# One-hot gate products of a PEER layer: two fp32 one-hot matrices replaced by one 256-column rounded-format pass per token

## What was changed

The first and second one-hot matrices are now built by one VectorE instruction for four tokens, without the gate, in the rounded format fp32r. ScalarE multiplies the first one-hot by the two halves of the gate (a rounded part and the rest), which gives 256 columns a token. TensorE does one fp32r matmul of 256 columns a token in place of one fp32 matmul of 128 columns, which appears as two passes. VectorE adds the two halves from PSUM into the table with a `tensor_reduce` over two elements. A turn is four tokens instead of eight, so there are 32 turns in place of 16; they follow four of every five parts from step 20 on, and the one-hot matrices are prepared four turns ahead. The one-hot buffers take 12,288 floats a partition in place of 8,192, over the memory that later holds the returned activations.

```diff
@@ -60,12 +60,13 @@
 STEPS = NE // CHUNK
 OT = 4
 OB = 8
-TT = 8
 KEPT = 3
 AHEAD = 4
 TURN_AFTER = 18
 SPREAD_FROM = 20
-SPREAD_LEAD = 0
+SPREAD_LEAD = 4
+TURNS = P // OT
+GROUP_TURNS = 16 // OT
 RESTS = 10
 ZEROS = 256
 FILLS = 4
@@ -195,6 +196,13 @@
 EMPTIED = emptied()
 
 
+def spread_turn(j, u):
+
+    at = (j - SPREAD_FROM) * PARTS + u
+    turn = at - at // 5
+    return turn if at >= 0 and at % 5 < 4 and turn < TURNS else None
+
+
 class Chain:
 
 
@@ -244,6 +252,7 @@
         posi = sb("posi", [P, NB], I32)
         posf = sb("posf", [P, NB])
         st = sb("st", [P, 10, 16])
+        gateT_hi = sb("gateT_hi", [P, P], F32R)
         cbias = sb("cbias", [P, 2, 2])
         w2 = sb("w2", [P, 2, 2, HD])
         b2 = sb("b2", [1, 2, HD])
@@ -261,6 +270,8 @@
         with ExitStack() as peer_only:
             a_hi = peer_only.enter_context(nc.sbuf_tensor("a_hi", [P, 4, T], F32R))
             a_lo = peer_only.enter_context(nc.sbuf_tensor("a_lo", [P, 4, T], F32R))
+            with ExitStack() as onehot_only:
+                onehot = onehot_only.enter_context(nc.sbuf_tensor("onehot", [P, OB, OT, 3, NKEY], F32R))
             peer_arena = peer_only.enter_context(nc.sbuf_tensor("peer_arena", [P, 14336], F32))
         arena = sb("arena", [P, 16384])
         ps = ctx.enter_context(nc.psum_tensor("ps", [P, 8, 512], F32))
@@ -301,7 +312,6 @@
         h_flat = h_tok[:, :, :].rearrange("p b n -> p (b n)")
         h_full = h_flat.rearrange("p (k t) -> p k t", k=KC)
         qryT = peer_arena[:, 0:16 * T].rearrange("p (c t) -> p c t", c=16)
-        onehot = peer_arena[:, 0:8192].rearrange("p (s k t n) -> p s k t n", k=2, s=OB, t=OT)
         score = peer_arena[:, 4096:8192].rearrange("p (b h n) -> p b h n", b=NB, h=PH)
         gates_in = peer_arena[:, 4096:8192].rearrange("p (s b n) -> p s b n", s=2, b=NB)
         keys = peer_arena[:, 10240:12288].rearrange("p (c n) -> p c n", n=NKEY)
@@ -321,7 +331,8 @@
         gate_of = late[:, 0:256].rearrange("p (b h k) -> p b h k", b=NB, h=PH)
         place_of = late[:, 256:384].bitcast(U32).rearrange("p (h k) -> p h k", h=PH)
         chosen = late[:, 384:896].rearrange("p (k b h n) -> p k b h n", k=2, b=NB, h=PH)
-        selT = late[:, 896:1280].rearrange("p (k t) -> p k t", k=3)
+        selT = late[:, 896:1152].rearrange("p (k t) -> p k t", k=2)
+        gateT_lo = late[:, 1152:1280]
         gates_first = nc.dram_tensor("gates_of_first", (P // 16, P, NKEY * 16), F32, kind="Internal").ap()
         gates_second = nc.dram_tensor("gates_of_second", (NE * P, 1), F32, kind="Internal").ap()
         acts_dram = nc.dram_tensor("acts_by_expert", (STEPS, P, EF * T), F32, kind="Internal").ap()
@@ -373,7 +384,7 @@
         names = """silu_c h_scaled ada_summed ada_used mod_taken mod_ready gate_out sumsq var std h_ready h_turned h_split tr_done tr_copied_act tr_copied_dve angles trig_ready
         rot_ready ret_scores ret_decayed ret_y ret_y_out ret_gate var_s std_s sbq_ready sb_z sb_exp sb_L sb_ls sb_cum
         sb_logw sb_w sb_y sb_y_out y_ready x1_ready sub_done sub_out
-        tr_hi a_hi_ready a_lo_ready score_max exp_done sel_ready sel_turned onehot_ready onehot_used spread_out weighed x2_ready
+        tr_hi a_hi_ready a_lo_ready score_max exp_done sel_ready sel_turned onehot_equal onehot_ready onehot_used spread_out weighed x2_ready
         zero_ready zrms zstd kv_ready kv_copied blk_ready hdn_raw_out hdn_turned hdn_out kcmp kvar kstd kcn_ready vcmp_out kct_copied
         s_done s_max p_ready pt_done pt_out o_done o_out cs_done c_max c_exp c_ready c_tr c_out co_done
         u_ready u_zeros u_stored u_shifted conv_out u2_ready x_out stored choose0 choose1""".split()
@@ -860,13 +871,13 @@
 
                 if turn >= 2:
                     pe.wait_ge(S["spread_out"], turn - 1)
-                for q in (2 * turn, 2 * turn + 1):
-                    pe.wait_ge(S["onehot_ready"], q + 1)
-                    for t in range(OT):
-                        at = (4 + 2 * (turn % 2)) * 512 + (q % 2 * OT + t) * NKEY
-                        mm = pe.matmul(psf[:, at:at + NKEY], onehot[:, q % OB, 1, t, :], onehot[:, q % OB, 0, t, :],
-                                       start=True, stop=True)
-                    mm.then_inc(S["onehot_used"], 1)
+                pe.wait_ge(S["onehot_ready"], turn + 1)
+                for t in range(OT):
+                    at = (4 + 2 * (turn % 2)) * 512 + t * 2 * NKEY
+                    token = onehot[:, turn % OB, t]
+                    mm = pe.matmul(psf[:, at:at + 2 * NKEY], token[:, 2, :], token[:, 0:2, :].rearrange("p k n -> p (k n)"),
+                                   start=True, stop=True)
+                mm.then_inc(S["onehot_used"], 1)
 
             for j in range(TURN_AFTER + 1, STEPS):
                 n = NTH["dn", j]
@@ -874,11 +885,11 @@
                 for u in range(PARTS):
                     split_landed(n, u)
                     column_part(bank, u)
-                    turn = (j - SPREAD_FROM) * PARTS + u + SPREAD_LEAD
-                    if 0 <= turn < P // TT:
+                    turn = spread_turn(j, u)
+                    if turn is not None:
                         spread_products(turn)
 
-            pe.wait_ge(S["spread_out"], P // TT)
+            pe.wait_ge(S["spread_out"], TURNS)
             for j in range(STEPS):
                 for u in range(PARTS):
                     pe.wait_ge(S["a_lo_ready"], j * PARTS + u + 1)
@@ -1253,22 +1264,19 @@
                 act.wait_ge(emptied_by["act"], emptied_count("dn", j))
                 act.dma_start(acts_dram[j], acts_out[j % KEPT]).then_inc(acts_stored[j % KEPT], 16)
 
-            def take_spread(turn):
-
-                group, e = turn // 2, turn % 2
-                u = group % 2
-                if turn == 0:
-                    act.wait_ge(gates_zeroed, 16 * FILLS)
-                if e == 0 and group >= 2:
-                    act.wait_ge(gates_stored[u], 16 * (group // 2))
-                act.wait_ge(S["onehot_used"], 2 * turn + 2)
-                at = (4 + 2 * e) * 512
-                act.copy(spread[u][:, :, e * TT:(e + 1) * TT],
-                         psf[:, at:at + TT * NKEY].rearrange("p (t n) -> p n t", n=NKEY)).then_inc(S["spread_out"], 1)
+            def weigh_onehots(q):
+
+                act.wait_ge(S["onehot_equal"], q + 1)
+                for t in range(OT):
+                    token, at = onehot[:, q % OB, t], q * OT + t
+                    act.activation(token[:, 1, :], token[:, 0, :].bitcast(F32), ACT.Copy, scale=gateT_lo[:, at:at + 1])
+                    ins = act.activation(token[:, 0, :], token[:, 0, :].bitcast(F32), ACT.Copy,
+                                         scale=gateT_hi[:, at:at + 1].bitcast(F32))
+                ins.then_inc(S["onehot_ready"], 1)
 
             def store_spread(group):
 
-                act.wait_ge(S["spread_out"], 2 * group + 2)
+                act.wait_ge(S["spread_out"], GROUP_TURNS * (group + 1))
                 act.dma_start(gates_first[group],
                               spread[group % 2].rearrange("p n t -> p (n t)")).then_inc(gates_stored[group % 2], 16)
 
@@ -1287,13 +1295,16 @@
                     part = SPLIT_BEFORE[NTH["dn", j]] + PARTS + u - FIRST_REST
                     if part % RESTS == 1 and 1 <= part // RESTS <= PH:
                         gate_exp(part // RESTS - 1)
-                    turn = (j - SPREAD_FROM) * PARTS + u + SPREAD_LEAD
-                    if 0 <= turn < P // TT:
-                        if turn >= 2 and turn % 2 == 0:
-                            store_spread(turn // 2 - 1)
-                        take_spread(turn)
-                    elif turn == P // TT:
-                        store_spread(turn // 2 - 1)
+                    if j == SPREAD_FROM - 1:
+                        weigh_onehots(u)
+                    turn = spread_turn(j, u)
+                    if turn is not None:
+                        if turn + SPREAD_LEAD < TURNS:
+                            weigh_onehots(turn + SPREAD_LEAD)
+                        if turn % GROUP_TURNS == 1 and turn > 1:
+                            store_spread(turn // GROUP_TURNS - 1)
+                        if turn == TURNS - 1:
+                            store_spread(turn // GROUP_TURNS)
                 down_gelu(j)
                 if j == 0:
                     take_scores(3)
@@ -1880,19 +1891,41 @@
             for u in range(PARTS):
                 next_rest()
             dve.wait_ge(S["sel_turned"], 1)
-            own(dve.tensor_copy(selT.rearrange("p k t -> p (k t)"), ps[:, 4, 0:3 * P]))
-
-            for q in range(P // OT):
-                if q % 2 == 0:
+            dve.tensor_copy(selT.rearrange("p k t -> p (k t)"), ps[:, 4, 0:2 * P])
+            own(dve.tensor_copy(gateT_hi[:, :], ps[:, 4, 2 * P:3 * P]))
+            own(dve.tensor_tensor(gateT_lo, ps[:, 4, 2 * P:3 * P], gateT_hi[:, :], ALU.subtract))
+
+            def equal_onehots(q):
+
```

(36 more changed lines are left out.)

## The computation

```python
def peer(h, w_query, sub_keys, expert_down, expert_up):   # h (1, 256, 1024)
    qry = (ht @ w_query).reshape(T, PEER_HEADS, 2, PEER_HALF)
    sub_scores = jnp.einsum('thpc,hpkc->thpk', qry, sub_keys)
    top_s, top_i = lax.top_k(sub_scores, K)                # K = 16, of 128 keys per half
    cand_s = top_s[:, :, 0, :, None] + top_s[:, :, 1, None, :]
    cand_id = top_i[:, :, 0, :, None] * N_KEYS + top_i[:, :, 1, None, :]
    best_s, best_c = lax.top_k(cand_s.reshape(T, PEER_HEADS, K * K), K)
    expert_id = jnp.take_along_axis(cand_id.reshape(T, PEER_HEADS, K * K), best_c, axis=-1)
    gate = jax.nn.softmax(best_s, axis=-1)
    ...
    def block(args):
        xb, ib, gb = args
        u = expert_down[ib]
        a = jnp.einsum('pd,ped->pe', xb, u)
        act = jax.nn.gelu(a, approximate=False) * gb
        v = expert_up[ib]
        return jnp.einsum('pe,ped->pd', act, v)
```

## Where the time went without the edit

| | before |
|---|---|
| median of three runs, us | 1410.16 (1405.48 to 1416.42) |
| profiled execution: its time, us | 1411.99 |
| profiled execution: span, us | 1410.2 |
| TensorE matmuls busy | 1307.7 us (93%) |
| VectorE busy | 989.1 us (70%) |
| ScalarE busy | 663.0 us (47%) |
| GpSimd busy | 284.6 us (20%) |
| chain that ended last, by engine | PE 88%, DVE 7%, DMA 2% |
| of it, the one-hot products (L867) | 2% |
| L867 matmuls, one record per pass | 256, from 535.9 to 607.5 us |

### One profiled run, no edit

The page is one execution under the profiler, slowest core; times in us unless marked ns, Lnnn a source line. Parts: engine busy times, 40 slices in busy tenths (PEclk is TensorE's granted clock), DMA queues, the critical chain, the costliest instruction groups (busy, mean ns, idle before and its releaser), DMA issues.

```text
span 1410.2 us, 20140 instructions
## 1 busy us (share of the span) xinstructions
PE 1307.7 (93%) x8154; PEld 1157.0 (82%) x8154; DVE 989.1 (70%) x1886; ACT 663.0 (47%) x862; POOL 284.6 (20%) x162
## 2 busy tenths in 40 slices
PE   3587988899999999999999999999979996999998
PEld 3476755899999999999988888888867685898987
DVE  5888754779999989954567676677765555555554
ACT  1346223245555654544554544545444464454543
POOL 0005000007887667772000000000000013000000
PEclk8789889899999999999999999999989997999999
DMA  9763633787877786887988787887743521455542
GB/s 344 246 230 115 222 134 119 251 304 222 254 247 231 244 256 175 270 295 255 361 313 284 271 311 281 284 285 275 268 151 138 192 99 66 143 189 206 180 179 90
DMA packets 143366, 316.61 MB, mean 225 GB/s; under 512 B 24347, under 2 KB 70684, under 8 KB 137898
## 3 DMA queue, kind: packets, MB, share of 16 engines
q1 hardware_dynamic: 106570, 264.92, 52.7%
q10 hardware_dynamic: 14016, 33.56, 6.3%
q0 software_dynamic: 22688, 16.86, 6.3%
HBM read 280.11 MB, written 35.20 MB: 224 GB/s over the span
## 4 chain that ended last, share of the span: by engine, by line
PE 88%; DVE 7%; DMA 2%; issue 1%; ACT 1%; SPq 1%; DVEq 0%; ACTq 0%
PE ps L643 11%; PE ps L644 11%; PE ps L645 11%; PE ps L657 10%; PE ps L656 10%; PE ps L655 10%; PE ps L621 4%; PE ps L623 4%; PE ps L622 3%; PE ps L867 2%; DMA arena<-in_ada_w 2%; PE ps L702 1%; PE ps L600 1%; DVE pages L1605 1%; PE ps L916 1%
## 5 line engine op out<-in xcount | busy, mean ns | idle before, releaser
L1529 DVE TENSOR_TENSOR w_lo<-wring,w_hi 128x1024 fp32r<-128x1024 f32 (+1 forms) x404 | 489.0, 1217 | 246.7 <-ACT w_hi L1118 242.9
L1118 ACT CAST w_hi<-wring 128x1024 fp32r<-128x1024 f32 (+1 forms) x404 | 420.6, 1045 | 348.7 <-PE ps L645 206.7
L643 PE MATMUL ps<-hT_hi,w_hi 128*128 128x256 f32 x1376 | 383.7, 279 | 5.3 <-DVE hT_lo L1554 5.3
L644 PE MATMUL ps<-hT_lo,w_hi 128*128 128x256 f32 x1376 | 381.7, 277 | 0.0
L645 PE MATMUL ps<-hT_hi,w_lo 128*128 128x256 f32 x1376 | 381.7, 277 | 0.0
L1481 POOL DMA_INDIRECT gates_of_second<-late x128 | 240.7, 1880 | 139.2 <-DVEq L1829 59.0
L643 PEld LDWEIGHTS ps<-hT_hi,w_hi 128*128 128x128 f32 x1376 | 259.6, 189 | 6.3 <-DVE hT_lo L1554 5.5
L645 PEld LDWEIGHTS ps<-hT_hi,w_lo 128*128 128x128 f32 x1376 | 259.6, 189 | 0.0
L644 PEld LDWEIGHTS ps<-hT_lo,w_hi 128*128 128x128 f32 x1376 | 259.1, 188 | 0.3
L657 PE MATMUL ps<-w_hi,a_lo 128*128 128x512 f32 x640 | 252.2, 394 | 0.0
L656 PE MATMUL ps<-w_lo,a_hi 128*128 128x512 f32 x640 | 251.0, 392 | 0.0
(11 more groups left out here) (300 smaller groups left out, 1315.6 us busy)
## 6 DMA issues: line engine op xcount, KB each, us to landing
wring<-in_peer_down SPq DMA_DIRECT2D x32, 2048.0 KB, 8.4
wring<-in_peer_up SPq DMA_DIRECT2D x32, 2048.0 KB, 7.8
wring<-in_w_in SPq DMA_DIRECT2D x12, 2048.0 KB, 8.2
pages<-in_ada_w POOLq DMA_DIRECT2D x8, 2048.0 KB, 8.5
acts_by_expert<-pages ACTq DMA_DIRECT2D x32, 512.0 KB, 4.5
peer_arena<-acts_by_expert SPq DMA_DIRECT2D x32, 512.0 KB, 8.6
wring<-in_w_up SPq DMA_DIRECT2D x8, 2048.0 KB, 8.7
wring<-in_w_down SPq DMA_DIRECT2D x8, 2048.0 KB, 9.2
```

What stands on the lines that cost most here:

```text
L643: pe.matmul(o, hi[:, k, :], hT_hi[:, k, :], start=(k == 0), stop=False)
L644: pe.matmul(o, hi[:, k, :], hT_lo[:, k, :], start=False, stop=False)
L1118: act.copy(split_part(kind, w_hi, u, width(kind, j)), part_of(kind, wring[:, n % RING, :], u, width(kind, j))).then_inc(split_hi, 1)
L1529: dve.tensor_tensor(lo, part_of(kind, wring[:, n % RING, :], u, width(kind, j)), hi, ALU.subtract)\
```

## A guess before measuring

TensorE bounds the kernel from step 20 of the down stage; after the change VectorE or ScalarE paces the 40 parts at 127 to 129 us, with waiting 130 against 138.5 us, 9 us less: 1401 us, between 1391 and 1411.

## On the chip

About level: a run takes 0.28% less time than it did.

| | before | after |
|---|---|---|
| median, us (20 runs each) | 1410.04 (1405.22 to 1416.42) | 1406.21 (1398.33 to 1413.80) |
| ratio to before, 95% interval | 1 | 0.9972 (0.9959 to 0.9985) |
| profiled execution: time and span, us | 1411.99, 1410.2 | 1405.55, 1403.6 |
| TensorE / VectorE / ScalarE busy, us | 1307.7 / 989.1 / 663.0 | 1299.2 / 1001.2 / 719.0 |

A forecast was written before the change was run, and what follows sets the result against it.

The forecast's parts named there:

- the later start of the returned activations' loads should stay hidden: Behind the down stage: loading the returned activations later was claimed to cost no time; no number was given.
- VectorE or ScalarE sets the pace at 127 to 129 us: Down stage, steps 20 to 29: after the change VectorE needs 127 us and ScalarE 129 us, more than TensorE's 122.3 us.
- 130 us for the 40 parts with the products: Down stage, steps 20 to 29: 127 to 129 us plus a little waiting between three engines, against 138.5 us before.
- the 0.30 us of the estimate: ScalarE in the down stage: estimated time of one 128-wide multiplication, from 1049 ns for 1024 columns and 405 ns for 256.
- its forecast of 122 us: TensorE over the 40 parts: 40 x 2.70 us of weight passes plus 14.4 us of one-hot passes, 122.3 us.
- The size of the products: TensorE's one-hot passes for 128 tokens in the down stage: 28.5 us before, 14.4 us after, saving 14 us alone.
- The strongest way to a slower kernel: Scaled 128-wide activations cost 484 ns like 256-wide ones: ScalarE's stage 176 us, kernel 1448 us; slower by over 1%: 0.12.

## Review

### Why the prediction was wrong

It forecast 1401 us, 9 us less than before; 1406.21 us was measured, 3.8 us less. That lies within the range of 1391 to 1411 us, but most of the gain did not come. The stage with the one-hot products gave what was forecast and more: in the trace its 40 parts (a part is a quarter of a step of the down weights) took 128.4 us in place of 139.8, where 130 in place of 138.5 had been forecast. The gain was lost behind it, at the step from the down weights to the up weights, which the prediction had put aside.

**The step that failed: "the later start of the returned activations' loads should stay hidden".** The prediction put this at nothing and gave no number for it. It did not stay hidden. The down stage ended 10.5 us earlier in the trace, and then TensorE stood idle for 6.8 us (7.0 us from the end of one stage to the first pass of the next), waiting for the gates with which the activations of the up stage are weighted, and ran its first nine up passes at half clock (granted clock 0.51; 427 ns apart in place of 229, some 1.8 us). 10.5 - 7 - 1.8 leaves 1.7 us at the end of the up stage. This is the main cause of the small gain. The new products are spread over 39 parts where the old ones took 16, so the last one ends 25 us ahead of the end of the down stage; before, it was 87 us. Behind it stand, in series, the sum, the store of the last table, the gate load and the weighting.

The kernel before shows how little room there was. Its activations were weighted from 689.4 us on, the first up pass can follow 4.1 us later, and the down stage ended at 694.7 us: 1.2 us were free. After the change the queue that loads everything waited 12.4 us for the last store. So the gate loads were issued 14.25 us ahead of the end of the down stage in place of 18.75 (4.5 us lost), and took 17.1 us to the weighting in place of 13.4 (3.7 us lost), with the four activation loads and a weight load asked for just ahead of them. 4.5 + 3.7 - 1.2 = 7.0 us, which is the gap.

What shows the cause: with the loads of the unchanged kernel held back until some 16 us ahead of the end of the down stage, and nothing else altered, TensorE stood idle for 7.0 us, ran at half clock behind it, and the kernel took 1420.89 us (ratio 1.0066, 1.0037 to 1.0095). In the changed kernel, with the last two groups of products left out and the bytes behind them kept, the idle time fell to 3.4 us where the two tables left empty were filled early, which held up GpSimd's additions to the other table and with them the gate loads; where they were filled later, idle time and half clock vanished. With only the activation and weight loads let ahead of the store, 4.6 us of idle time stayed, so the order of these loads alone does not set the step.

Nor does the start of the gate loads alone. In the eight traces the time from asking for the first gates to the weighting goes with how long ahead of them the activations had been asked for: 16.8 to 18.1 us where that was 2.3 to 2.5 us, 13.4 to 15.1 us at 10.9 to 11.1 us, 8.0 us at 16.0 us, and 6.5 us at 23.8 us. In the run without idle time the gate loads started hardly earlier than in the changed kernel (14.9 us ahead of the end) and were fast. The late last store pushes all these loads together; how much of the gap is the late start and how much the crowding was not taken apart.

**"VectorE or ScalarE sets the pace at 127 to 129 us", and 130 us for the 40 parts with the products.** The length was nearly right, at 128.4 us, and that was luck, as the reason was wrong. TensorE was busy for all of 123.5 us there, while VectorE was busy for 111 and ScalarE for 116 us. The work of both was sized well: the scaled 128-wide multiplications are recorded with 392 ns but start 0.29 us apart, against the 0.30 us of the estimate. What made TensorE slower than its forecast of 122 us is the spacing of the 256-column passes: 117.8 ns through this whole stage and to the end of the down stage, in place of the 0.112 us taken from the stretch beside it, where the starts are 113.3 ns apart (0.112 us is 30.00 us over 267 passes, a count that takes in some that only reach over the edges of the stretch).

**The size of the products.** The prediction had them fall from 28.5 to 14.4 us; four passes took 0.48 us, so 128 took 15.4 us, 13.1 us less. At the end of the down stage 10.5 us of these were left. The longer spacing accounts for the rest: before the change the passes were 113.3 ns apart again from the last product on (607.6 us), and after it they stayed at 117.8 ns to the end of the down stage, which for the 768 passes of the last eight steps costs an estimated 768 x 4.4 ns = 3.4 us, a little more than the 2.6 us that are missing.

**The strongest way to a slower kernel**, scaled activations of 484 ns one after the other, did not come, since they overlap (392 ns long, 0.29 us from start to start).

What stays open: what brings the longer spacing about. All six traces that have the new products have it from the first of these on, one already from the transposes 14 us ahead, and a pause of TensorE ahead of them did not keep it away. And the time does not confirm the worth of the gap: the run without it was 10.3 us below the kernel before, where 16.5 us were expected (3.9 of the change, 3.8 of the products left out, 8.8 of the idle time and half clock). In its trace the up passes were 233.3 ns apart in place of 228.9, worth 6.8 us; whether all its executions have that spacing is not known. The up passes of the unchanged kernel with its loads held back had it too.

### What to carry to other kernels

When a stage that bounds the kernel is made shorter, read from the trace how much room the loads of the next stage have at its end: here it was 1.2 us, and of the 10.5 us gained 8.8 us were lost there. Work that is spread thinly to fit beside other work ends later, and what hangs on its last piece (sum, store, load, weighting: 32 us here) must still fit behind it. A queue that issues in order passes one late wait (12.4 us here) on to every load behind it, and loads that were then asked for close together took longer: 17.1 us here, and 8.0 us where those ahead of them had been asked for 16 us earlier.

### What the runs showed of the hardware

The spacing of TensorE's passes at full granted clock has two levels that last for hundreds of passes: 113.3 or 117.8 ns for 256 columns, 228.9 or 233.3 ns for 512 columns, so the same 4.4 ns for either width. In the trace of the changed kernel the longer spacing came with the transposes at 518 us and stayed until the gap at 681 us; in the five other traces with the new products it came with the first of these. In the kernel before it also came with the transposes, went to and fro from 593 us on, where the first pass behind a group of products starts 0.26 to 0.28 us after its last one, and was gone behind the last product (607.6 us). In that kernel with its loads held back, whose code up to there is the same, the passes behind the transposes stayed 113.3 ns apart. So the level is not set by the code alone. The Trainium skill, TensorE: Matmul & The Clock Gate, in the section "Wait — 56ns, not 53.3ns?", puts the distance of back-to-back matmuls at the higher clock at columns / 2.4 GHz + 2.5 ns. By that an estimate for 256 columns is 109.2 ns; the traces here show 113.3 and 117.8 ns, and the measurement decides.

After the gap of 6.8 us the granted clock was at the lower of its two levels (0.51 in the stretch from 687.7 to 691.6 us), and 512-column passes were 427 ns apart in place of 229. The busy time of that stretch, with the granted clock behind the engines:

```profile
687.72:691.60 3.88, 3.88 (x9) 3.11 (x10) 3.88 (x6) 3.27 (x5) 0.00 (x0) 0.51 1.03 418
```

The same page of the Trainium skill, in "What's actually happening", names these two levels, 1.2 GHz after idle time and 2.4 GHz when busy; the trace agrees, with 512 columns / 1.2 GHz = 426.7 ns.
